# Row sums of the second attention map: from TensorE to GpSimd and VectorE

## What was changed

The second map's half of P (columns 512 to 1023) is added up elsewhere. In three steps of four GpSimd adds it to `accp`; in the fourth VectorE adds all 1024 columns of P to a 1024-wide `acc`. The "L" items are gone from TensorE, from the plan and from the banks. "L2" comes at a fixed slot, 68 after the chunk's first, and sums `acc` and `accp` together. The exponential waits for GpSimd's sum in place of the "L" item before it overwrites a buffer. The small transfers through DRAM that GpSimd issued are issued by SyncE, each in two slots (write, then read back); within a slot the single items are issued ahead of the plan's matmuls; two temporaries (`ta`, `tb`) lie in a free part of `KA`.

```diff
-            if 4 <= r <= 64 and r % 4 == 0:
-                specials.append(Item("L", (c, r // 4 - 1), 1, s))
...
+            if r == 68:
+                specials.append(Item("L2", c, 1, s))
...
+def by_pool(n):
+    return n % 4 != 3
...
+POOL_STEPS = 48
...
+def pool_count(n):
+
+    return sum(1 for c in BCH if c < n // 64) * POOL_STEPS + (sum(1 for k in range(n % 64 + 1) if by_pool(k)) if is_b(n) else 0)
...
@@ att_tensor
-            if it.kind == "L":
-                c, q = it.key
-                n0 = 64 * c + 4 * q
-                p.wait_ge(f.a_p, n0 + 4)
-                for i in range(4):
-                    ins = p.e.matmul(out[32 * i:32 * i + 32, :], lhsT=g.ones_b[:, 0:32], rhs=f.P[(n0 + i) % RP][:, 512:1024], start=True, stop=True)
-                ins.then_inc(f.p_l, 1)
...
             elif it.kind == "L2":
+                acc = f.acc[(it.n - 1) % 2]
                 p.wait_ge(f.v_acc, 64 * it.n)
...
+                for i in range(8):
+                    p.e.matmul(out[:, i:i + 1], lhsT=acc[:, i * 128:(i + 1) * 128], rhs=g.ones_f[:, 0:1], start=True, stop=(i < 4))
+                    if i >= 4:
+                        p.wait_ge(f.o_acc, POOL_STEPS * it.n)
+                        ins = p.e.matmul(out[:, i:i + 1], lhsT=f.accp[(it.n - 1) % 2][:, (i - 4) * 128:(i - 3) * 128], rhs=g.ones_f[:, 0:1], start=False, stop=True)
...
@@ att_scalar
                 a.wait_ge(f.v_acc, b_count(old))
-                a.wait_ge(f.p_l, PLAN.at[("L", (old // 64, old % 64 // 4))].n)
+                a.wait_ge(f.o_acc, pool_count(old))
...
@@ att_vector
+            elif by_pool(n):
+                v.wait_ge(f.v_acc, nb - 1)
+                v.e.tensor_tensor(out=acc[:, 0:512], in0=acc[:, 0:512], in1=P[:, 0:512], op=ALU.add).then_inc(f.v_acc, 1)
...
             else:
                 v.wait_ge(f.v_acc, nb - 1)
-                v.e.tensor_tensor(out=acc[:], in0=acc[:], in1=P[:, 0:512], op=ALU.add).then_inc(f.v_acc, 1)
+                v.e.tensor_tensor(out=acc[:], in0=acc[:], in1=P[:], op=ALU.add).then_inc(f.v_acc, 1)
...
-            elif what == "L":
-                c, q = it.key
-                acc = f.acc2[(it.n + 15) // 16 % 2]
-                v.wait_ge(f.p_l, it.n)
...
-                    v.e.tensor_tensor(out=acc[:], in0=acc[:], in1=B, op=ALU.add).then_inc(f.v_l, 1)
...
@@ att_pool
+        n = s - 1
+        if 0 <= n < NSTEP and is_b(n) and by_pool(n):
+            k = pool_count(n)
+            acc = f.accp[(k - 1) // POOL_STEPS % 2]
+            P = f.P[n % RP]
+            pool.wait_ge(f.a_p, n + 1)
...
+            else:
+                pool.wait_ge(f.o_acc, k - 1)
+                pool.e.tensor_tensor(out=acc[:], in0=acc[:], in1=P[:, 512:1024], op=ALU.add).then_inc(f.o_acc, 1)
```

More of the change, by code:

```diff
@@ L90, in consts_vector @@
     v.e.memset(g.ones_f[:], 1.0)
-    v.e.memset(g.r32_f[:], 1.0 / 32)
-    v.e.memset(g.ones_b[:], 1.0)
     v.e.memset(g.half_n[:], -0.5)
@@ L378 @@
 QAT = {KORD.index(t): i for i, t in enumerate(OWN) if i}
-HOLD = {"QA": 4, "QB": 4, "QT": 4, "G": 2, "KX": 2, "KY": 2, "VB": 2, "L": 2, "L2": 4, "MS": 4, "YA": 2, "YB": 2, "WO": 2, "NF": 4, "GT": 4, "UP": 2, "DN": 2, "NL": 4}
+HOLD = {"QA": 4, "QB": 4, "QT": 4, "G": 2, "KX": 2, "KY": 2, "VB": 2, "L2": 4, "MS": 4, "YA": 2, "YB": 2, "WO": 2, "NF": 4, "GT": 4, "UP": 2, "DN": 2, "NL": 4}
 def is_b(n):
@@ L623, in build_slots @@
         e = it.last
-        if kind in ("KX", "KY", "VB", "L"):
+        if kind in ("KX", "KY", "VB"):
             dve[e + 2].append((kind, it))
@@ L644, in build_slots @@
             dve[e + 2].append(("RL", it))
-            pool[e + 3].append(("RL", it))
+            sp[e + 3].append(("LW", it))
+            sp[e + 6].append(("LR", it))
             dve[e + 10].append(("DD", it))
@@ L649, in build_slots @@
             pool[e + 3].append(("MS", it))
+            sp[e + 4].append(("MW", it))
+            sp[e + 7].append(("MR", it))
             dve[e + 10].append(("OB", it))
@@ L659, in build_slots @@
             pool[e + 3].append(("RR", it))
+            sp[e + 4].append(("RW", it))
+            sp[e + 6].append(("RB", it))
             for c in range(8):
@@ L763, in wait_bank @@
         return
-    sem = {"QA": f.v_qa, "QB": f.v_qb, "QT": f.v_qt, "G": f.a_g, "KX": f.v_kx, "KY": f.v_ky, "VB": f.v_vb, "L": f.v_l, "L2": f.v_rl, "MS": f.a_ms, "YA": f.v_ya, "YB": f.v_yb,
+    sem = {"QA": f.v_qa, "QB": f.v_qb, "QT": f.v_qt, "G": f.a_g, "KX": f.v_kx, "KY": f.v_ky, "VB": f.v_vb, "L2": f.v_rl, "MS": f.a_ms, "YA": f.v_ya, "YB": f.v_yb,
            "WO": f.v_wo, "DN": f.v_dn, "NF": f.a_nf, "NL": f.a_nl, "GT": f.v_gt, "UP": f.v_up}[pr.kind]
@@ L769, in done_sem @@
 def done_sem(f, kind):
-    return {"QA": f.p_qa, "QB": f.p_qb, "QT": f.p_qt, "G": f.p_g, "KX": f.p_kx, "KY": f.p_ky, "VB": f.p_vb, "L": f.p_l, "L2": f.p_l2, "MS": f.p_ms, "YA": f.p_ya, "YB": f.p_yb,
+    return {"QA": f.p_qa, "QB": f.p_qb, "QT": f.p_qt, "G": f.p_g, "KX": f.p_kx, "KY": f.p_ky, "VB": f.p_vb, "L2": f.p_l2, "MS": f.p_ms, "YA": f.p_ya, "YB": f.p_yb,
             "WO": f.p_wo, "DN": f.p_dn, "NF": f.p_nf, "NL": f.p_nl, "GT": f.p_gt, "UP": f.p_up}[kind]
@@ L932, in att_tensor @@
                         ins.then_inc(f.p_h, 1)
[L933 to L938, removed]
         for it in PLAN.single[s]:
@@ L941, in att_tensor @@
             out = bank_ap(g, it.bank)
-            if it.kind == "L":
-                c, q = it.key
-                n0 = 64 * c + 4 * q
-                p.wait_ge(f.a_p, n0 + 4)
-                for i in range(4):
-                    ins = p.e.matmul(out[32 * i:32 * i + 32, :], lhsT=g.ones_b[:, 0:32], rhs=f.P[(n0 + i) % RP][:, 512:1024], start=True, stop=True)
-                ins.then_inc(f.p_l, 1)
-            elif it.kind == "QT":
+            if it.kind == "QT":
                 p.wait_ge(f.v_qp, it.n)
@@ L969, in att_tensor @@
                     ins = p.e.matmul(out[:, i:i + 1], lhsT=g.w.ss[:, i * 128:(i + 1) * 128], rhs=g.ones_f[:, 0:1], start=True, stop=True)
+                ins.then_inc(done_sem(f, it.kind), 1)
+        for it, m in PLAN.jobs[s]:
+            job_waits(g, f, p, it, m)
+            lhsT, rhs = job_operands(g, f, it, m, slice(0, 128))
+            ins = p.e.matmul(bank_ap(g, it.bank), lhsT=lhsT, rhs=rhs, start=(m == 0), stop=(m == it.nmm - 1))
+            if m == it.nmm - 1:
                 ins.then_inc(done_sem(f, it.kind), 1)
@@ L1039, in att_vector @@
             nb = b_count(n)
-            acc = f.acc1[(nb - 1) // 64 % 2 ^ 1]
+            acc = f.acc[(nb - 1) // 64 % 2]
             P = f.P[n % RP]
@@ L1044, in att_vector @@
                 v.wait_ge(f.p_l2, (nb - 1) // 64 - 1)
-                v.e.tensor_copy(acc[:], P[:, 0:512]).then_inc(f.v_acc, 1)
+                v.e.tensor_copy(acc[:, 0:512], P[:, 0:512]).then_inc(f.v_acc, 1)
+            elif by_pool(n):
+                v.wait_ge(f.v_acc, nb - 1)
+                v.e.tensor_tensor(out=acc[:, 0:512], in0=acc[:, 0:512], in1=P[:, 0:512], op=ALU.add).then_inc(f.v_acc, 1)
+            elif n % 64 == 3:
+                v.wait_ge(f.v_acc, nb - 1)
+                v.e.tensor_tensor(out=acc[:, 0:512], in0=acc[:, 0:512], in1=P[:, 0:512], op=ALU.add)
+                v.e.tensor_copy(acc[:, 512:1024], P[:, 512:1024]).then_inc(f.v_acc, 1)
             else:
                 v.wait_ge(f.v_acc, nb - 1)
-                v.e.tensor_tensor(out=acc[:], in0=acc[:], in1=P[:, 0:512], op=ALU.add).then_inc(f.v_acc, 1)
+                v.e.tensor_tensor(out=acc[:], in0=acc[:], in1=P[:], op=ALU.add).then_inc(f.v_acc, 1)
         c = s // 64 - 1
@@ L1192, in att_vector @@
                 v.wait_ge(w.d_g[i % 3], 16 * (i // 3 + 1))
-                v.e.tensor_tensor(out=w.ta[:], in0=B, in1=w.gt[i % 3][:, 0:512], op=ALU.mult).then_inc(f.v_ya, 1)
+                v.e.tensor_tensor(out=w.ta, in0=B, in1=w.gt[i % 3][:, 0:512], op=ALU.mult).then_inc(f.v_ya, 1)
             elif what == "YB":
@@ L1198, in att_vector @@
                 v.wait_ge(f.p_up, 22 * it.key[0])
-                v.e.tensor_tensor(out=w.tb[:], in0=B, in1=w.gt[i % 3][:, 512:1024], op=ALU.mult).then_inc(w.v_tb, 1)
+                v.e.tensor_tensor(out=w.tb, in0=B, in1=w.gt[i % 3][:, 512:1024], op=ALU.mult).then_inc(w.v_tb, 1)
                 v.wait_ge(f.v_ya, it.n)
                 v.wait_ge(w.v_tb, it.n)
-                v.e.tensor_tensor(out=w.yT[:, it.key[1], :], in0=w.ta[:], in1=w.tb[:], op=ALU.add).then_inc(f.v_yb, 1)
+                v.e.tensor_tensor(out=w.yT[:, it.key[1], :], in0=w.ta, in1=w.tb, op=ALU.add).then_inc(f.v_yb, 1)
             elif what in ("WO", "DN"):
@@ L1242, in att_pool @@
     for s in range(s0, s1):
+        n = s - 1
[4 more added lines that the diff above has]
+            pool.wait_ge(f.a_p, n + 1)
+            if n % 64 == 0:
+                pool.wait_ge(f.p_l2, (k - 1) // POOL_STEPS - 1)
+                pool.e.tensor_copy(acc[:], P[:, 512:1024]).then_inc(f.o_acc, 1)
+            else:
+                pool.wait_ge(f.o_acc, k - 1)
```

(57 more changed lines are left out.)

## The computation

```python
def diff_attention(q, k, v, lam):          # q, k: (b, 4 heads, 2 maps, 8192, 64); v: (b, 4, 8192, 128)
    def block(qi):
        sc = jnp.einsum('bhcqd,bhcsd->bhcqs', qi, k).astype(jnp.float32) * scale
        p = jax.nn.softmax(sc, axis=-1)
        diff = (p[:, :, 0] - lam * p[:, :, 1]).astype(v.dtype)
        return jnp.einsum('bhqs,bhse->bhqe', diff, v)
    ...
ob = rms_norm(ob, subln_b[l]) * (1.0 - lambda_init)
```

## Where the time went without the edit

| what | value |
|---|---|
| time, median of 3 runs | 3281.84 us (3251.11 to 3295.29) |
| profiled execution: its time | 3251.74 us |
| profiled execution: span of the slowest core | 3250.7 us |
| spans of the 8 cores | 3227.2 to 3250.7 us, granted clock 0.951 to 0.959 |
| TensorE matmul busy | 2917.1 us (90%) |
| VectorE busy | 1776.1 us (55%) |
| ScalarE busy | 2253.4 us (69%) |
| GpSimd busy | 391.2 us (12%) |
| chain of waits that ended last | TensorE 72%, VectorE 9%, ScalarE 6%, DMA 4% |

### Profiler output for the unedited kernel

One profiled execution on the slowest core, in us unless ns is written; L12 is line 12 of the kernel. 1 busy time (PEld: TensorE's weight loads), 2 busy tenths in 40 slices (PEclk: granted clock), 3 DMA queues, 4 the chain that ended last, 5 costly groups with the idle time before them and its releaser, 6 DMA issues.

```text
span 3250.7 us, 61653 instructions; the slowest of 8 cores (3227.2 to 3250.7 us)
## 1 busy us (share of the span) xinstructions
PE 2917.1 (90%) x19402; PEld 1147.0 (35%) x19402; DVE 1776.1 (55%) x2713; ACT 2253.4 (69%) x2602; POOL 391.2 (12%) x371
## 2 busy tenths in 40 slices
PE   4889888999999999889999889998889997899887
PEld 3672323333333333333333333333333332333333
DVE  5883334332222221046668877777877768775533
ACT  2568887888899999997778666676757765663111
POOL 3351110112322310000000000000000000000000
PEclk8769999999999999999999999999989999999988
DMA  6654232324434333043334433334533335233533
GB/s 185 192 190 122 64 102 69 98 68 109 116 93 124 87 81 75 3 140 94 98 93 131 119 80 110 101 113 132 146 90 110 109 113 170 79 101 101 172 108 123
DMA packets 162329, 358.36 MB, mean 110 GB/s; under 512 B 21728, under 2 KB 56864, under 8 KB 152736
## 3 DMA queue, kind: packets, MB, share of 16 engines
q1 hardware_dynamic: 152880, 308.66, 30.8%
q0 software_dynamic: 9136, 45.74, 7.7%
HBM read 343.16 MB, written 68.30 MB: 127 GB/s over the span
## 4 chain that ended last, share of the span: by engine, by line
PE 72%; DVE 9%; issue 7%; ACT 6%; DMA 4%; DVEq 0%; POOL 0%; ACTq 0%; SPq 0%; POOLq 0%
PE ps L936 29%; PE ps L903 12%; PE ps L902 9%; PE ps L887 8%; PE ps L886 6%; ACT P L985 5%; PE ps L947 2%; DVE acc L1048 2%; PE ps L188 1%; DMA xf<-x_T 1%; PE ps L195 1%; DMA rrn<-r_scr 1%; DVE acc L1165 1%; DMA r_scr<-rp 1%; PE ps L964 0%
## 5 line engine op out<-in xcount | busy, mean ns | idle before, releaser
L985 ACT ACTIVATE P<-ps 128x1024 bf16<-128x1024 f32 x2048 | 1979.8, 1028 | 494.9 <-PE ps L886 331.3
L1048 DVE TENSOR_TENSOR acc<-acc,P 128x512 f32<-128x512 f32 x1008 | 694.9, 689 | 213.5 <-ACT P L985 184.9
L902 PE MATMUL ps<-P,vb 64*128 64x512 bf16 x4096 | 622.6, 385 | 6.3 <-DVE o L1061 6.3
L903 PE MATMUL ps<-P,VA 64*128 64x512 bf16 x4096 | 618.7, 381 | 0.0
L887 PE MATMUL ps<-qc,KA 64*128 64x512 bf16 x2048 | 401.9, 386 | 67.4 <-ACT P L985 51.4
L936 PE MATMUL ps<-yT,W 128*128 128x512 bf16 x1664 | 413.9, 390 | 50.6 <-DVE acc L1165 21.9
L886 PE MATMUL ps<-qc,kb 64*128 64x512 bf16 x2048 | 401.7, 389 | 28.6 <-ACT P L985 22.4
L902 PEld LDWEIGHTS ps<-P,vb 64*128 64x128 bf16 x4096 | 207.8, 96 | 177.4 <-issue 25.1
L903 PEld LDWEIGHTS ps<-P,VA 64*128 64x128 bf16 x4096 | 209.5, 95 | 152.1 <-issue 15.3
L936 PEld LDWEIGHTS ps<-yT,W 128*128 128x128 bf16 x1664 | 147.8, 99 | 304.7 <-issue 169.2
L887 PEld LDWEIGHTS ps<-qc,KA 64*128 64x128 bf16 x2048 | 113.8, 93 | 396.8 <-issue 358.5
(11 more groups left out here) (176 smaller groups left out, 2354.2 us busy)
## 6 DMA issues: line engine op xcount, KB each, us to landing
W<-w_scr SPq DMA_DIRECT2D x352, 256.0 KB, 2.9
kb<-k_scr SPq DMA_DIRECT2D x128, 256.0 KB, 3.2
vb<-v_scr SPq DMA_DIRECT2D x128, 256.0 KB, 3.9
kxf<-x_T SPq DMA_DIRECT2D x14, 2048.0 KB, 11.6
w_scr<-w_all POOLq DMA_DIRECT2D x100, 256.0 KB, 4.4
xf<-x_T SPq DMA_DIRECT2D x16, 1024.0 KB, 10.0
oaT<-x_T SPq DMA_DIRECT2D x16, 1024.0 KB, 10.6
ktb<-tab_b SPq DMA_DIRECT2D x16, 512.0 KB, 4.1
```

Source lines behind the costliest of these rows:

```text
L902: return p.e.matmul(out, lhsT=f.vb[i % 4][r, (kt % 8) * 128:(kt % 8 + 1) * 128], rhs=rhs, start=start, stop=stop)
L903: return p.e.matmul(out, lhsT=g.VA[r, kt, 64 * m:64 * m + 128], rhs=rhs, start=start, stop=stop)
L985: a.e.activation(out=f.P[n % RP][:], in_=g.PS[n % 2][:], func=AF.Exp, scale=0.125).then_inc(f.a_p, 1)
L1048: v.e.tensor_tensor(out=acc[:], in0=acc[:], in1=P[:, 0:512], op=ALU.add).then_inc(f.v_acc, 1)
```

## Measured

New time over old: 1.085, so slower.

The changed kernel is slower: the ratio of its time to that of the kernel before is 1.085, with a 95% interval of 1.072 to 1.099. The profiled execution took 3536.4 us against 3251.74 us before.

The account below looks back on a forecast made before the run. TensorE set the old pace, 6.08 us for four steps; GpSimd's 5.9 us plus some VectorE waiting was to bring about the same, giving back TensorE's gain of at most 135 us. Forecast 3290 us, range 3155 to 3480 us.

Parts of the forecast that it names:

- TensorE would give back 135 us at most: Attention steps of the second kind: dropping row-sum matmuls and their idle time saves TensorE 0.53 us in each of 256 groups.
- VectorE's own work hardly moves: VectorE, per four steps: the wider addition adds 0.53 us, the dropped addition of the matmul result saves 0.68 us.
- GpSimd's addition costs between 4.6 and 7.2 us for four steps, taken at 5.9: GpSimd, four steps: additions at 1.54 us each need 4.6 us without collision, 7.2 us with all collisions; middle taken.
- Some extra waiting on VectorE: VectorE, four steps: a little waiting on top of GpSimd's 5.9 us brings them to about the old 6.08 us.
- up to 2.6 us of waiting for four steps: GpSimd, four steps: time lost to 3.29 us of VectorE additions with both inputs in SBUF, at 0.96 per 1.22 us.
- The strongest way to the other side, 7.2 us for four steps and about 3570 us: Every collision paid in full, GpSimd sets the pace, 256 x 1.1 us more; slower by over 2% was given 0.34.
- The small transfers and the tail bring little: Small transfers moved to SyncE and the unchanged last 290 us: little gain expected, no size given.

## Looking back

### Why the prediction was wrong

The main cause of the outcome: while GpSimd adds, a VectorE instruction with both inputs in SBUF has to wait, and VectorE had little time to spare. VectorE's 512-wide addition went from 689 to 1133 ns and its work per four steps from 4.60 to 6.45 us of 7.25 us. Leaving out GpSimd's additions alone brought the addition back to 690 ns and the profiled time from 3536 to 3198 us; keeping them but giving VectorE a one-input instruction of the same length in three steps of four brought the time to 3304 us.

- **TensorE would give back 135 us at most.** The kernel with the row-sum matmuls gone and no additions of GpSimd took 0.980 of the time before, 67 us less by the means (3206.2 against 3273.4 us). Between the profiled executions it was 54 us, and only 32 us of them came in mixer B, where the matmuls had been; 25 us came behind it. So this term was a quarter of its bound. The direction was right, the size was not. One term had been put at nothing: at a chunk's end TensorE now sums 1024 columns of `acc` and 512 of `accp` over the partitions where it summed 1024 in all, which took 4.5 us a chunk in place of 3.0, 24 us over 16 chunks. TensorE's granted clock in mixer B was also 0.94 in that kernel instead of 0.97, and its value matmul took 393 instead of 386 ns; what that cost was not separated.
- **VectorE's own work hardly moves.** Right as far as it went: by itself it was 4.56 us per four steps without GpSimd's additions (988.69 busy of 1300 us, 868 exponentials) against 4.60 before.
- **GpSimd's addition costs between 4.6 and 7.2 us for four steps, taken at 5.9.** GpSimd's addition was priced from its scaling, 1.54 us. The addition took 1.15 us alone and 1.46 us with its waits, so three cost 4.4 us of 7.25, below the low bound. GpSimd had time to spare all along (467 us idle before its additions, of 1300) and the exponential's wait for it cost nothing: with GpSimd adding a constant tile and no exponential waiting for it the kernel took 3549 us. The Trainium skill (GPSIMD Engine Reference, Performance versus the Vector engine) gives 4497 ns for an addition of 2048 columns; a quarter, 1124 ns, would be an estimate by that page, close to the measured 1152 ns.
- **"Some extra waiting on VectorE".** This is the step that failed. The collision was seen in the trace of the kernel before, where one VectorE operation took 0.97 us instead of 0.69 beside GpSimd, and then up to 2.6 us of waiting for four steps were charged to GpSimd, the engine that could afford it. VectorE was charged only what lies between 5.9 us and about 6.08 us, some 0.2 us. For VectorE's additions alone it came to 3 x (1133 - 690) + (1487 - 1225) = 1.59 us for four steps, by the means after and without GpSimd's additions. VectorE had been 75% busy, 1.5 us idle in four steps of 6.10, so its idle time could not take this up. VectorE reached 89% busy and four steps took 7.25 us.
- **The strongest way to the other side, 7.2 us for four steps and about 3570 us.** The numbers are close to the measured 7.25 us and 3536 us, but the engine named was wrong. It said that GpSimd sets the pace, and GpSimd was busy 61% of mixer B (1600 to 2900 us), with 0% of the chain that ended last. The agreement is by chance.
- **The small transfers and the tail bring little.** The part behind mixer B's additions became 26 us shorter (268 instead of 295 us). That is little beside the 285 us that were lost, but it is nearly half of the 54 us that the kernel without GpSimd's additions gained. Which of the plan, the order of the items and the transfers brought it was not tried. Together they did no harm, since the kernel with all of them and without GpSimd's additions was faster than the one before.

### What to carry to other kernels

Before moving work to an idle GpSimd, look at what VectorE does at the same time: count its instructions that take both inputs from SBUF, and its fast one-input conversions. In this kernel either engine could wait for most of the other's instruction (a VectorE addition took up to 1.69 us instead of 0.68, a GpSimd one up to 2.32 instead of 1.15). So reckon the waiting on both, and price the change by the engine with less time to spare: here that was VectorE, and the 39% of GpSimd that stayed free were of no use. VectorE instructions that take one input from PSUM, or a reduction of one input, ran beside GpSimd at their own speed (678 to 684 ns and 682 ns for 512 columns); work of that kind can be paired with it.

### What was not expected of the hardware

- VectorE's and GpSimd's additions took turns even when they read different tiles (1114 ns with a constant tile, 1133 ns with the shared one, 690 ns without GpSimd).
- A VectorE conversion from f32 to bf16 with a single input went from 422 to 834 ns, doubled, while two-input instructions with one input in PSUM took 678 and 683 ns beside GpSimd's additions.
- TensorE's granted clock fell with the change from 0.97 to 0.89 in mixer B, and its value matmul went from 386 to 410 ns; its busy share had fallen from 91% to 79%. Without GpSimd's additions the clock was 0.94 at a busy share of 92%, below the 0.97 of the kernel before at 91%. What in the change lowers the granted clock, and how much of the lost time came by way of it, was not settled.
